# The instruction order of a hand-scheduled hybrid layer: both unit streams, the recurrence chains and some sixty single steps placed anew

## The chip, the cores and the metric

The kernel runs on the 8 cores of one Trainium2 chip. Every core computes 256 of the 2048 output rows and runs the same program, without talk between the cores. The metric is the device time of the slowest core in microseconds (us), as the median of several runs; lower is better. Five engines of a core work side by side, each on its own list of instructions in program order: TensorE (PE in the profile; PEld is its loading of weights), VectorE (DVE), ScalarE (ACT), GpSimd (POOL) and SyncE (SP), which here issues the DMAs.

## The reference

One decoder layer with two groups of heads on the same normalised input, and a last norm:

```python
h = rmsnorm(x, norm_w)
proj = h @ w_in                       # gq gk gv gz gb ga dq dk dvv dz
qkv = silu(causal_depthwise_conv([gq, gk, gv], conv_w))   # 4 taps
gq, gk = l2norm(gq), l2norm(gk)
beta, g = sigmoid(gb), -exp(a_log) * softplus(ga + dt_bias)
o_a = chunk_gated_delta_rule(gq, gk, gv, g, beta)         # 4 heads x 128
o_a = rmsnorm(o_a, gdn_norm_w) * silu(gz)
o_b = diff_attention(dq, dk, dvv, slopes, lam)            # 4 heads, causal, ALiBi
o_b = rmsnorm(o_b, diff_norm_w) * (1 - lam_init) * silu(dz)
x = x + concat(o_a, o_b) @ w_out
out = rmsnorm(x, final_norm_w)
```

The delta rule holds a 128x128 state per head and walks over the sequence: `v_new = u - w @ S`, `o = q_dec @ S + a_qk @ v_new`, `S = S * exp(gl) + k_dec.T @ v_new`, where `u` and `w` come from the inverse of a unit lower triangular matrix. The attention takes the softmax of two score maps, subtracts `lam` times the second from the first, and multiplies by V. The sequence has 2048 rows, the model 1024 columns.

## The kernel before

A core gets the sequence up to the end of its own 256 rows, padded in front to 2048, so that all cores do the same work: 16 tiles of 128 rows. Projections are three fp16 matmuls for one product (high by high, high by low, low by high), with `xTh`/`xTl` the high and low parts of the transposed input and `W` the two parts of up to four weights at a time.

The program is a list of **steps** with a kind, a head and an index. They are:

- **The x phase.** For each of 16 row tiles: `xq` loads x and takes its square sum on ACT (`Ys,xsm<-SC`), `xa` normalises on DVE (`vb`, L1617), `xb` makes 8 transposes on PE (L998), whose results ACT evicts to `xTh` and DVE to `xTl` (L1625), and `ba` makes 16 small matmuls for the gates (L1011 to L1014). Behind the last tile a chain of small steps makes the gates of all heads; `gate_g` and its neighbours wait on DVE's `sc` (L1571).
- **Weights.** `wl` loads one of 32 weights of 128 columns into the stage `wst`, `w` converts it to fp16 on ACT (`W<-wst`), and two steps `w_low` make its low halves on DVE (L1528). Of the first four weights (`w 0` to `w 3`) the first serves the K columns of head 0, the last its V columns. The same stage later carries w_out: `wol k` and `wo k`, k = 0 to 7, load a piece of 512 KB, convert it on ACT (`xTh<-wst`) and make the low part on DVE (`xTl<-wst`, L1528).
- **Projection units.** `conv h j` (K, V and q columns), `dk`, `dv`, `dq` and `z` of head h in 2 or 4 pieces each (L985), the bulk of PE's work. `tap` and `convb` filter and silu a conv unit on DVE (L1678, L1686, tile `Ck` for keys and `Cv` for values).
- **Gram and inverse.** `gram h g` makes the key products of four tiles (L1070), `grama` scales them (L1746, tile `A`), `gbm` makes the decays (POOL `A<-A,after` L1952, then four passes of ACT), `sub h half` inverts the 16x16 blocks in 33 small steps on POOL (L1977, L1980), `expand` spreads them, and levels `y` (L1117, L1121) and `z2` (L1137 to L1142) complete the inverse. `tk` and `tv` transpose keys and values (L1082).
- **Recurrence.** Per tile `s1` (S against keys, L1157, then DVE makes `Rt`, L1776), `s2` (L1171, then ACT evicts `vn`) and `s3` (L1180, then DVE updates `S`, L1793). The 16 tiles of a head are one chain in which each step needs the one before; `s1` of the last tiles also waits for ACT's `o1r`.
- **Attention.** `sc` makes scores (L1197), `ex` and `pr` are the two exponentials over 1920 keys and their row sums (ACT `SC,sm<-SC,sm,headc`), `prg` the scaled probabilities (ACT `SC<-SC,sm`), `pt` transposes (L1209), `pv` multiplies by V (L1222).
- **The end.** `on`, `ota`, `oa` and `obn`, `otb`, `ob` normalise, transpose and multiply by w_out (L1253) for the two groups of heads.

What sets the order is a set of tables at the top of the file. `main_units` (L187) lays out two streams of projection units, one of the delta heads and one of the attention heads, between the ends given in `DELTA` and `DIFF`, each unit moved by its entry of `UNIT_OFFSETS`. `chain_of` (L147) spreads the `y`, `z2`, `s1`, `s2`, `s3` steps of a head evenly between the two ends in `CHAINS`. `schedule` (L272) gives every other step the position of the step that it follows plus a distance from `LAG`, `SCORES` or `FIRST_WEIGHTS`, and adds the step's own entry of `OFFSETS`. One unit of position is one projection piece. The list of an engine is all steps in order of position plus the engine's shift for that kind:

```python
ORDER = {engine: [step for _, _, step in sorted((pos + shift.get(step[0], 0), n, step) for pos, n, step in PLACED)]
         for engine, shift in SHIFT.items()}
...
            for kind, *a in ORDER["tensor"]:
```

`build` (L531) walks that list for each of five engines and emits the instructions with their waits on semaphores, so an instruction that waits holds up all that stands behind it on its engine.

Of the kernel before, what the change touches and what calls it, by code (L numbers as in the profile page):

```python
# [98 lines left out]
LAG = {"gb_y": 0.486, "gb_gram": 4.905, "x_load": 1.519, "x_norm": 0.664, "x_step": 1.463, "ba": 1.839, "gates": 2.447,
       "w_load": 0.33, "w": 2.2, "tap": 0.612, "tap_step": 0.4, "silu": 2.5, "gb": -3.053, "gbm": 0.256, "gram": 1.33,  # L100
       "grama": 0.816, "gdump": 1.769, "gread": 5.055, "tv": 2.743, "sub": 4.203, "tput": 16.554, "tget": 21.423, "oq":
       4.089, "e2": 1.497, "gq": 4.809, "expand": 2.214, "ofin": 1.907, "sc": 1.0, "map": 4.133, "ex": 4.322, "pr":
       10.192, "prg": 11.623, "prg_step": 0.64, "pt": 14.3, "pt_step": 0.643, "pv": 17.799, "pvf": 19.095, "wol":
       -0.881, "oin": 6.604, "on": 1.025, "ota": 1.065, "oa": 5.961, "oa_step": 2.908, "obn": 1.456, "w_low": 0.93,
       "wo": 1.979, "wo_step": 2.304, "x_first": -3.0, "gates_gram": 7.2, "gates_gb": 5.826, "gram_step": 2.51,
       "gate_step": 1.0, "lam_in": 3.501, "full": 0.5}
SHIFT = {"tensor": {"s2": 0.152, "s1": 0.215},
         "scalar": {"prg": -1.27},
         "vector": {"convb": 0.175},
         "gpsimd": {"sub": 9.368, "gram": 2.117},  # L110
         "sync": {"xq": -0.034}}


OFFSETS = {("ba", 2): 0.79, ("ba", 3): 2.064, ("gbm", 1, 1): 1.818, ("gram", 0, 2): 0.775, ("grama", 0, 0): -0.258,
# [1976 lines left out]
```

How the kernel before makes its waits and increments, by code:

```python
        def wait(eng, s, value):  # L687
            if value > 0:
                eng.wait_ge(s, value)
# [53 lines left out]
        def pj_wait(pe, key):  # L744
            b, n = PJ_PLACES[key]
            if n:
                pe.wait_ge(*freed(PJ_BANKS[b][n - 1]))
# [11 lines left out]
        def turn_wait(pe, key):  # L760
            b, n = TURN_PLACES[key]
            if n:
                pe.wait_ge(*turn_freed(TURN_BANKS[b][n - 1]))
# [1 line left out]
        def sq_wait(pe, key):  # L766
            n = SQ_UNITS[key]
            if n == 0:
                pe.wait_ge(g_dve, GATE_PRODUCTS)
            elif SQ_KEYS[n - 1][0] == "gram":
                pe.wait_ge(a_ready, NG * SQ_KEYS[n - 1][1] + SQ_KEYS[n - 1][2] + 1)
            else:
                _, h, g, v = SQ_KEYS[n - 1]
                pe.wait_ge(y_sb, LEVELS * (NG * h + g) + v + 1)
# [29 lines left out]
        @block.sync  # L805
# [36 lines left out]
                elif kind == "wl":  # L842
                    (w,) = a
                    if w < NW - 1:
                        continue
                    wait(sp, w_lo, 2 * w if w >= NW else 2)
                    sp.dma_start(wst[:], first_weight(w)).then_inc(w_land, 16)
                elif kind == "gate_out":
                    sp.wait_ge(g_act, 4)
                    sp.dma_start(g_scr, gcs).then_inc(gc_out, 16)
                elif kind == "gb":
                    h, g = a
                    if (h, g) == (0, 0):
                        sp.wait_ge(gc_out, 16)
                        sp.wait_ge(g_act, 5)
                        sp.wait_ge(g_dve, LAMBDA_SUMS)
                    if h:
```

## Time and profile before

| | us |
|---|---|
| median of 3 runs (lowest to highest) | 785.17 (782.17 to 786.37) |
| the profiled execution's own time | 780.14 |
| its span on the slowest core (core 5); all cores | 778.3; 772.6 to 778.3 |
| busy: PE, DVE, ACT, POOL | 687.8, 467.7, 334.2, 214.6 |
| TensorE clock granted, mean of each core | 0.962 to 0.968 of full speed |

The profiled execution is one of its own, 5.0 us below the median; its span is 1.8 us shorter than its time, and that is the work before the first and behind the last instruction. A row of the timeline gives the start, the duration, the engine, the line, what is written and read, and, in brackets, how long the engine had stood idle before it and whose work ended that wait. A row of the waits sums those idle times for one line and one releaser. In a window's row the granted clock (PEclk) is the last figure but two: 1.00 is full speed, 2.4 GHz, and 0.50 would be a stretch at the lower level, 1.2 GHz, throughout.

### The profile page before, as it was taken

How to read it: one execution, taken by the hardware profiler on the slowest of the kernel's cores; microseconds unless marked ns; L12 is line 12 of the kernel's file. 1: busy time of each engine (PE TensorE's matmuls, PEld its weight loads, DVE VectorE, ACT ScalarE, POOL GpSimd, SP SyncE). 2: the span in 40 equal slices, each digit the busy share in tenths (PEclk: the TensorE clock that was granted, in tenths of full speed). 3: DMA queues.
4: the chain of work that ended last, by engine and by line, in shares of the span. 5: the costliest groups of instructions: out<-in, count | busy, mean ns of one | idle time of the engine just before them, and what ended most of it. 6: DMA issues, size and time to landing. Idle time of an engine off the chain costs nothing. (4 is left out here: it accounts for less than half of the span.)

```text
span 778.3 us, 17991 instructions; the slowest of 8 cores (772.6 to 778.3 us)
## 1 busy us (share of the span) xinstructions
PE 687.8 (88%) x6997; PEld 483.9 (62%) x6997; DVE 467.7 (60%) x1137; ACT 334.2 (43%) x775; POOL 214.6 (28%) x473
## 2 busy tenths in 40 slices
PE   1898889899899989999899999999997899868786
PEld 1866565576555755796576566975674586666552
DVE  2698584466977752745776743558854643546634
ACT  3665351346536432452642433534633333363511
POOL 1321036263115515201136144011245360101010
PEclk9998999999999999999999999999998999978698
DMA  7444020423111221310001222111101331210201
GB/s 252 142 136 147 3 85 20 109 69 75 57 33 44 60 69 35 76 43 18 30 18 59 56 64 48 56 43 33 29 27 43 80 79 56 83 55 1 96 28 54
DMA packets 46082, 48.86 MB, mean 63 GB/s; under 512 B 29040, under 2 KB 33840, under 8 KB 45872
## 3 DMA queue, kind: packets, MB, share of 16 engines
q1 hardware_dynamic: 45424, 47.08, 21.3%
q8 instruction: 56, 0.92, 0.5%
q10 hardware_dynamic: 576, 0.65, 0.3%
q14 instruction: 26, 0.21, 0.1%
HBM read 40.60 MB, written 7.11 MB: 61 GB/s over the span
## 5 line engine op out<-in xcount | busy, mean ns | idle before, releaser
L985 PE MATMUL bank<-xTh,W 128*128 128x512 f16 (+3 forms) x944 | 284.0, 361 | 5.0 <-DVE W L1528 4.9
L985 PE MATMUL bank<-xTl,W 128*128 128x512 f16 (+3 forms) x472 | 168.8, 360 | 0.0
L985 PEld LDWEIGHTS bank<-xTh,W 128*128 128x128 f16 x944 | 92.8, 100 | 86.5 <-issue 10.7
L985 PE MATMUL bank<-W,xTh 128*128 128x128 f16 x1280 | 117.5, 221 | 0.3 <-DVE kkv L1528 0.3
L985 PE MATMUL bank<-W,xTl 128*128 128x128 f16 x640 | 112.9, 221 | 0.0
L985 PEld LDWEIGHTS bank<-W,xTh 128*128 128x128 f16 x1280 | 100.3, 99 | 7.9 <-issue 5.8
L985 PEld LDWEIGHTS bank<-xTl,W 128*128 128x128 f16 x472 | 47.0, 99 | 29.1 <-issue 1.4
L985 PEld LDWEIGHTS bank<-W,xTl 128*128 128x128 f16 x640 | 63.4, 99 | 0.0
L1999 POOL TENSOR_TENSOR TU<-TC,block 128x256 f32<-128x256 f32 x32 | 25.9, 832 | 134.7 <-PE bank L1171 130.2
L1528 DVE SCALAR_TENSOR_TENSOR W<-wst,W 128x512 f16<-128x512 f32 x60 | 43.5, 730 | 16.4 <-ACT W L1260 16.3
L1528 DVE SCALAR_TENSOR_TENSOR kkv<-bank,kkv 128x512 f16<-128x512 f32 x32 | 22.0, 689 | 43.9 <-ACT kkv L1260 43.9
L1260 ACT ACTIVATE raw<-bank 128x512 f32<-128x512 f32 (+1 forms) x36 | 20.7, 574 | 60.4 <-PE bank L985 60.1
L1977 POOL TENSOR_TENSOR prod<-A,T 64x15 f32<-64x15 f32 (+7 forms) x120 | 44.0, 366 | 9.4
L1980 POOL TENSOR_TENSOR T<-T,prod 64x15 f32<-64x15 f32 (+7 forms) x120 | 42.5, 354 | 9.4
L1180 PE MATMUL bank<-vn,kd 128*128 128x128 f32 x120 | 27.4, 312 | 18.3 <-ACT vn L1260 18.2
L1822 DVE CUSTOM_DVE_ANT_0 SC<-bank,keys 128x512 f32<-128x512 f32 (+2 forms) x64 | 38.8, 635 | 6.4 <-PE bank L1197 6.3
L1260 ACT ACTIVATE vn<-bank 128x128 f32<-128x128 f32 x64 | 17.6, 275 | 54.6 <-PE bank L1171 54.4
L1958 POOL TENSOR_TENSOR nr<-nr,nhalf 128x4 f32<-128x4 f32 x16 | 16.8, 1051 | 87.7 <-DVE nr L1732 87.7
L1260 ACT ACTIVATE W<-wst 128x1024 f16<-128x1024 f32 x30 | 31.5, 1051 | 18.9 <-DMA wst<-in_w 18.9
L1678 DVE SCALAR_TENSOR_TENSOR Cv<-raw,cw,Cv 128x512 f32<-128x512 f32 x48 | 37.8, 787 | 1.0
L1763 DVE COPY_PREDICATED TU<-level,bank 128x512 f32<-128x512 uint8 x32 | 23.3, 728 | 24.7 <-PE bank L1139 24.6
L1678 DVE SCALAR_TENSOR_TENSOR Ck<-raw,cw,Ck 128x512 f32<-128x512 f32 x48 | 37.3, 778 | 1.1
(217 smaller groups left out, 1337.3 us busy)
## 6 DMA issues: line engine op xcount, KB each, us to landing
wst<-in_w SPq DMA_DIRECT2D x30, 512.0 KB, 3.8
SC<-in_x SPq DMA_DIRECT2D x16, 512.0 KB, 4.8
A<-g_scr SPq DMA_DIRECT2D x16, 256.0 KB, 3.7
a_scr<-A SPq DMA_DIRECT2D x16, 256.0 KB, 2.2
wst<-in_w_out SPq DMA_DIRECT2D x8, 512.0 KB, 3.8
keys<-in_c_keys SPq DMA_DIRECT2D x1, 1024.0 KB, 10.5
A<-a_scr SPq DMA_DIRECT2D x64, 8.0 KB
TC<-t_scr SPq DMA_DIRECT2D x16, 64.0 KB, 4.2
```

The lines of the kernel that those rows point to most:

```text
L985: mm = pe.matmul(dst, lhs, rhs, start=start, stop=stop)
L1180: pe.matmul(DS, kd[:, g % 2, j, :], vn[:], start=True, stop=True).then_inc(ds_mm, 1)
L1260: return nc.scalar.activation(out_, in_, func, **kw)
L1528: return dve.scalar_tensor_tensor(out=dst, in0=src, scalar=scale, in1=hi, op0=ALU.mult, op1=ALU.subtract)
L1678: op = dve.scalar_tensor_tensor(out=dst, in0=src, scalar=tap_w, in1=dst, op0=ALU.mult, op1=ALU.add)
L1763: dve.copy_predicated(TU[:, g % 2, :, :, :], level[:, v, :, :][:, :, None, :].to_broadcast([P, 2, GC, 64]), ZB[v % 2][:].rearrange("p (s c ...
L1822: dve.tensor_tensor_reduce(SC[:, m, cols], src[:, 0:front * P], keys[:, cols], 1.0, -3e38, ALU.add, ALU.max, sm[:, at + b:at + b + 1]).the ...
L1958: pool.tensor_tensor(nr2[:, h % 2, RT, at], nr2[:, h % 2, SSE, at], nhalf[:].to_broadcast([P, GC]), ALU.pow)\
L1977: pool.tensor_tensor(prod16[on, below, known], A16[on, below, k:k + 1].to_broadcast(shape), T16[on, k:k + 1, known].to_broadcast(shape), A ...
L1980: pool.tensor_tensor(T16[on, below, known], T16[on, below, known], prod16[on, below, known], ALU.add)\
L1999: op = pool.tensor_tensor(TU[:, g % 2, side, :, :].rearrange("p c (b j) -> p c b j", b=64 // BB), rows, mask, ALU.mult)
```

## The change

Only the tables change; functions, instructions and waits are the same. The table lines grow by ten, so a line of the kernel now stands ten lines further down. The two orders hold the same steps; on PE 366 of 748 steps stand at another place, most of them by one to four places, the `tv` transposes of heads 1 to 3 by six to eight, and some steps of head 3 by up to 13.

```diff
-DELTA = (None, (67.969, 111.101), (133.331, 178.538), (209.575, 252.241))
+DELTA = (None, (68.159, 111.15), (137.381, 177.96), (209.027, 253.584))
...
-DIFF = (None, (78.417, 139.498), (152.308, 215.972), (230.273, 283.793))
-CHAINS = ((58.813, 119.325), (122.524, 189.245), (192.684, 259.055), (259.405, 323.18))
-SCORES = (2.982, 2.809, 0.852, 1.866)
-FIRST_WEIGHTS = (-0.739, -0.6, 3.365, 8.917)
...
+DIFF = (None, (77.311, 139.382), (151.208, 211.936), (229.592, 283.479))
+CHAINS = ((58.813, 119.326), (122.393, 189.146), (192.595, 259.055), (255.798, 323.118))
+SCORES = (3.133, 0.893, 0.931, 1.788)
+FIRST_WEIGHTS = (-1.811, -0.498, 3.802, 11.516)
...
-       "wo": 1.979, "wo_step": 2.304, "x_first": -3.0, "gates_gram": 7.2, "gates_gb": 5.826, "gram_step": 2.51,
...
+       0.177, "wo_step": 2.864, "x_first": -2.745, "gates_gram": 6.645, "gates_gb": 5.874, "gram_step": 1.967,
```

`UNIT_OFFSETS` goes from 12 to 25 entries, `OFFSETS` from 32 to 57, and in `SHIFT` POOL's `gram` goes from 2.117 to 5.684. Three places of the order show what that does. Rows are instructions in the order of one engine; `x2` means two alike in a row.

**ACT in the x phase, around the fourth weight.** `W<-wst` is `w 3`; `xTh<-bank` evicts the transposes of a row tile; `Ys,xsm<-SC` is the square pass of a later tile; `th<-Ck` belongs to the first `convb`; `kkv<-bank` is a piece of `dk`. Before:

```order
L1260 ACTIVATE Ys,xsm<-SC 128x1024
L1260 ACTIVATE th<-Ck 128x512
L1260 ACTIVATE W<-wst 128x1024
L1260 ACTIVATE xTh<-bank5 128x4x128
L1260 ACTIVATE xTh<-bank6 128x4x128
L1260 ACTIVATE Ys,xsm<-SC 128x1024
L1260 ACTIVATE kkv<-bank1 128x512
L1260 ACTIVATE xTh<-bank2 128x4x128
```

And now:

```order
L1270 ACTIVATE th<-Ck 128x512
L1270 ACTIVATE Ys,xsm<-SC 128x1024
L1270 ACTIVATE xTh<-bank5 128x4x128
L1270 ACTIVATE xTh<-bank6 128x4x128
L1270 ACTIVATE Ys,xsm<-SC 128x1024
L1270 ACTIVATE kkv<-bank1 128x512
L1270 ACTIVATE xTh<-bank2 128x4x128
L1270 ACTIVATE xTh<-bank3 128x4x128
L1270 ACTIVATE Ys,xsm<-SC 128x1024
L1270 ACTIVATE W<-wst 128x1024
```

The conversion of `w 3` stood right behind `th<-Ck`; it now stands behind two more square passes, a `kkv` eviction and the evictions of two row tiles. On DVE its low halves move in the same way.

**PE in head 0, tile 7 of the recurrence.** `bank<-S,Ck` is `s1`, `bank<-Rt,UF` is `s2`, `bank<-Ys,TU` a level `z2`, `bank<-ident,Ck` the key transposes `tk`; the L985 rows are projection matmuls. Before:

```order
L985 MATMUL bank<-xTh,W 128x512
L1157 MATMUL bank<-S,Ck 128x128
L1171 MATMUL bank<-Rt,UF 128x128
L1142 MATMUL bank<-Ys,TU 64x64 x4
L1082 MATMUL bank<-ident,Ck 128x128 x4
L985 MATMUL bank<-xTh,W 128x512
```

And now:

```order
L1167 MATMUL bank<-S,Ck 128x128
L1152 MATMUL bank<-Ys,TU 64x64 x4
L1092 MATMUL bank<-ident,Ck 128x128 x4
L995 MATMUL bank<-xTh,W 128x512
...
L995 MATMUL bank<-xTh,W 128x512
L1181 MATMUL bank<-Rt,UF 128x128
L995 MATMUL bank<-xTh,W 128x512
```

Before, `s2` followed `s1` at once. Now the level, the key transposes and a run of projection matmuls stand between the two.

**ACT at the last pieces of w_out, head 3.** `xTh<-wst` is `wo`, `SC,sm<-SC,sm,headc` an exponential of the attention, `vn<-bank` the eviction behind `s2`, and `SC<-SC,sm` the probabilities `prg`. Before:

```order
L1260 ACTIVATE xTh<-wst 128x1024
L1260 ACTIVATE kkv<-bank 128x4x128
L1260 ACTIVATE UF<-TU 64x4x64 x2
L1260 ACTIVATE xTh<-wst 128x1024
L1260 ACTIVATE SC,sm<-SC,sm,headc 128x1920
L1260 ACTIVATE vn<-bank 128x128
L1260 ACTIVATE Ys<-bank 64x256
L1260 ACTIVATE SC<-SC,sm 128x512 x3
L1260 ACTIVATE kd<-bank,sc 128x128 x4
L1260 ACTIVATE SC<-SC,sm 128x384
```

And now:

```order
L1270 ACTIVATE vn<-bank 128x128
L1270 ACTIVATE xTh<-wst 128x1024
L1270 ACTIVATE Ys<-bank 64x256
L1270 ACTIVATE SC,sm<-SC,sm,headc 128x1920
L1270 ACTIVATE vn<-bank 128x128
L1270 ACTIVATE xTh<-wst 128x1024
L1270 ACTIVATE SC<-SC,sm 128x512
L1270 ACTIVATE kd<-bank,sc 128x128 x4
L1270 ACTIVATE SC<-SC,sm 128x512 x2
```

The last `wo` stood ahead of the second exponential and of the `vn` eviction behind it; it now stands behind both, and the probabilities follow it.

## Rows read from the trace of the kernel before

**Rows 1.** Page, the span and the busy time of each engine

```profile
span 778.3 us, 17991 instructions; the slowest of 8 cores (772.6 to 778.3 us)
...
PE 687.8 (88%) x6997; PEld 483.9 (62%) x6997; DVE 467.7 (60%) x1137; ACT 334.2 (43%) x775; POOL 214.6 (28%) x473
```

**Rows 2.** Windows by stage: us, busy (x) of PE PEld DVE ACT POOL, PEclk, DMA share, GB/s

```profile
0.00:107.00 107.00, 77.68 (x826) 57.87 (x827) 69.84 (x132) 54.45 (x110) 22.12 (x42) 0.95 0.43 134
107.00:580.00 473.00, 447.68 (x4644) 311.46 (x4643) 299.68 (x777) 208.99 (x502) 149.10 (x330) 1.00 0.18 49
...
690.00:707.00 17.00, 10.70 (x81) 9.07 (x81) 8.17 (x16) 10.36 (x21) 1.90 (x2) 0.60 0.05 21
```

**Rows 3.** Timeline of PE, 24 to 107 us: start, us, instruction, idle before and releaser

```profile
24.02 0.27 PE L985 MATMUL bank<-xTh,W 128*128 128x128 f16 x1 [3.05 <-DVE W L1528]
...
52.24 0.18 PE L1012 MATMUL bank<-A,xTh 128*128 128x16 f16 x1 [1.10 <-DVE xTl L1625]
...
68.64 1.09 PE L998 MATMUL bank<-ident,vb 128*128 128x128 f32 x8 [1.24 <-DVE vb L1617]
...
71.29 0.19 PE L1012 MATMUL bank<-A,xTh 128*128 128x16 f16 x1 [1.56 <-DVE xTl L1625]
...
74.25 1.91 PE L998 MATMUL bank<-ident,vb 128*128 128x128 f32 x8
...
90.07 0.43 PE L1020 MATMUL bank<-sc,osb 128*128 128x64 f32 x2 [3.25 <-DVE sc L1571]
```

**Rows 4.** Timeline of DVE, low halves of the fourth weight; then ACT, a square pass

```profile
49.70 1.28 DVE L1528 SCALAR_TENSOR_TENSOR W<-wst,W 128x512 f16<-128x512 f32 x2
...
51.75 1.07 ACT L1260 ACTIVATE Ys<-SC 128x1024 bf16<-128x1024 f32 x1
```

**Rows 5.** Waits of PE, 107 to 580 us: tile, line, releaser, sum, times, longest

```profile
PE bank L1180 <- ACT vn L1260: 5.0, 7, 1.2
PE bank L1070 <- DVE Ck L1686: 5.0, 8, 1.3
PE bank L1171 <- DVE Rt L1776: 2.6, 6, 1.0
PE bank L1137 <- ACT Ys L1260: 2.5, 2, 1.4
PE bank L1117 <- DVE A L1746: 1.7, 1, 1.7
PE bank L985 <- DVE W L1528: 0.9, 1, 0.9
```

**Rows 6.** Timeline of ACT, then PE, at the end of head 2

```profile
595.75 1.28 ACT L1260 ACTIVATE A<-A,sc 128x128 f32<-128x128 f32 x4 [5.43 <-POOL A L1952]
...
597.24 0.79 PE L1180 MATMUL bank<-vn,kd 128*128 128x128 f32 x2 [4.15 <-ACT vn L1260]
```

**Rows 7.** Tile `wst` on ACT: count, duration ns min/median/max, first and last start

```profile
L1260 ACT ACTIVATE xTh<-wst x8: 1049/1056/1058, 648.5 to 692.3; 128x1024 f16<-128x1024 f32 x8
```

**Rows 8.** Timeline of PE, head 3 from the last w_out piece on

```profile
695.54 0.80 PE L1180 MATMUL bank<-vn,kd 128*128 128x128 f32 x2 [4.76 <-ACT vn L1260]
...
707.61 1.90 PE L1222 MATMUL bank<-kkv,SC 128*128 128x128 f16 x31
...
717.90 0.49 PE L1157 MATMUL bank<-S,Ck 128*128 128x128 f32 x2 [0.56 <-DVE S L1793]
...
721.83 0.49 PE L1157 MATMUL bank<-S,Ck 128*128 128x128 f32 x2 [0.44 <-DVE S L1793]
...
746.87 0.80 PE L1157 MATMUL bank<-S,Ck 128*128 128x128 f32 x2 [0.46 <-ACT o1r L1260]
```

**Rows 9.** Windows of three block inversions on POOL, the last one head 3's first

```profile
244.76:262.53 17.77, 17.28 (x180) 11.79 (x181) 15.87 (x31) 9.07 (x18) 15.29 (x34) 1.00 0.16 49
...
300.02:311.87 11.85, 11.85 (x154) 7.64 (x152) 3.30 (x6) 2.98 (x8) 9.36 (x34) 1.00 0.20 51
...
578.85:594.22 15.37, 14.24 (x85) 8.33 (x84) 7.91 (x14) 3.81 (x11) 12.88 (x34) 1.00 0.23 73
```

More of the change, by code:

```diff
@@ L90 @@
               "dq dz k0 k1 v0 v1 k2 k3 v2 v3")
-DELTA = (None, (67.969, 111.101), (133.331, 178.538), (209.575, 252.241))
-UNIT_OFFSETS = {("dv", 1, 2): -1.793, ("conv", 2, 8): 2.058, ("dk", 1, 0): -0.664, ("dv", 2, 2): 0.475, ("conv", 2, 3): -2.563,
-                ("conv", 1, 6): 0.204, ("conv", 2, 6): -3.878, ("conv", 2, 4): -5.47, ("dk", 2, 1): -0.952, ("conv", 2, 7):
-                -0.271, ("conv", 3, 7): -1.086, ("conv", 1, 1): 2.101}
-DIFF = (None, (78.417, 139.498), (152.308, 215.972), (230.273, 283.793))
@@ L96 @@
-CHAINS = ((58.813, 119.325), (122.524, 189.245), (192.684, 259.055), (259.405, 323.18))
-SCORES = (2.982, 2.809, 0.852, 1.866)
-FIRST_WEIGHTS = (-0.739, -0.6, 3.365, 8.917)
[L99 to L104, printed above, removed]
-       "wo": 1.979, "wo_step": 2.304, "x_first": -3.0, "gates_gram": 7.2, "gates_gb": 5.826, "gram_step": 2.51,
-       "gate_step": 1.0, "lam_in": 3.501, "full": 0.5}
@@ L107 @@
[L107 to L114, printed above, removed]
[4 rows of a table removed]
-           -0.661, ("w_low", 20, 1): -1.628, ("w_low", 22, 1): -1.989, ("w_low", 9, 1): -0.622, ("xa", 0): -12.207, ("y",
-           0, 3, 0): -0.127, ("y", 2, 1, 1): -1.894, ("y", 2, 2, 2): 0.685, ("y", 2, 3, 0): -0.482}
+DELTA = (None, (68.159, 111.15), (137.381, 177.96), (209.027, 253.584))
@@ new lines @@
+UNIT_OFFSETS = {("dv", 1, 2): -1.151, ("conv", 2, 8): 2.058, ("dk", 1, 0): 2.909, ("dv", 2, 2): 0.475, ("conv", 2, 3): -1.364,
+                ("conv", 1, 6): 0.09, ("conv", 2, 6): -6.841, ("conv", 2, 4): -3.676, ("conv", 3, 3): 4.326, ("conv", 1, 8):
[4 rows of a table added]
+DIFF = (None, (77.311, 139.382), (151.208, 211.936), (229.592, 283.479))
+CHAINS = ((58.813, 119.326), (122.393, 189.146), (192.595, 259.055), (255.798, 323.118))
+SCORES = (3.133, 0.893, 0.931, 1.788)
+FIRST_WEIGHTS = (-1.811, -0.498, 3.802, 11.516)
@@ new lines @@
+LAG = {"gb_y": 0.5, "gb_gram": 4.655, "x_load": 1.5, "x_norm": 0.669, "x_step": 1.463, "ba": 2.234, "gates": 2.447,
+       "w_load": -0.082, "w": 2.2, "tap": 0.612, "tap_step": 0.4, "silu": 2.48, "gb": -2.828, "gbm": 0.409, "gram":
+       1.33, "grama": 0.816, "gdump": 2.277, "gread": 5.656, "tv": 5.423, "sub": 4.035, "tput": 18.411, "tget": 21.623,
+       "oq": 3.984, "e2": 0.177, "gq": 4.77, "expand": 1.67, "ofin": 1.338, "sc": 1.0, "map": 4.137, "ex": 4.322, "pr":
+       10.094, "prg": 11.6, "prg_step": 0.618, "pt": 14.3, "pt_step": 0.656, "pv": 17.799, "pvf": 19.556, "wol": -0.41,
+       "oin": 6.641, "on": 1.068, "ota": 1.182, "oa": 5.912, "oa_step": 2.884, "obn": 1.651, "w_low": 0.93, "wo":
+       0.177, "wo_step": 2.864, "x_first": -2.745, "gates_gram": 6.645, "gates_gb": 5.874, "gram_step": 1.967,
+       "gate_step": 0.887, "lam_in": 2.95, "full": 0.598}
@@ new lines @@
+SHIFT = {"tensor": {"s2": 0.152, "pv": 0.077, "s1": 0.215},
+         "scalar": {"prg": -1.27, "xb": -0.376, "tk": 0.09, "e2": 0.522, "full": 0.877, "pv": 0.338},
+         "vector": {"convb": 0.175, "dk": 0.497, "wo": 0.097, "gq": 0.086},
+         "gpsimd": {"sub": 9.368, "gram": 5.684},
+         "sync": {}}
+OFFSETS = {("ba", 3): 2.125, ("convb", 3, 0): -0.776, ("e2", 1): 3.018, ("gate_g",): 0.435, ("gq", 2): -0.761, ("gq", 3):
+           1.123, ("gram", 0, 1): 0.764, ("gram", 0, 2): 0.775, ("gram", 0, 3): 0.3, ("gram", 3, 1): 0.244, ("grama", 1,
[7 rows of a table added]
+           ("sc", 3, 0, 1): 0.292, ("sc", 3, 0, 2): 0.223, ("w_low", 0, 0): -7.968, ("w_low", 0, 1): -6.002, ("w_low", 1,
+           0): -3.695, ("w_low", 1, 1): -3.738, ("w_low", 17, 1): -0.661, ("w_low", 20, 1): -1.628, ("w_low", 28, 1):
+           -1.05, ("w_low", 3, 0): -0.888, ("w_low", 3, 1): -0.626, ("w_low", 8, 1): -0.45, ("w_low", 9, 1): -0.622, ("xa",
+           0): -63.19, ("xb", 0): -1.866, ("xb", 2): -0.217, ("xb", 3): -0.561, ("y", 0, 0, 1): 0.206, ("y", 0, 2, 0):
+           1.096, ("y", 0, 3, 0): -0.856, ("y", 2, 1, 1): -1.894, ("y", 2, 2, 2): 0.685}
```

15 rows, old and new, of tables (OFFSETS, UNIT_OFFSETS) are left out of this document.

## The prediction

> **What bounds the kernel now.** The page first: PE is busy 687.8 of 778.3 us, with the other engines far behind it [rows 1]. Its instructions don't change, so the time is that fixed work plus two things that an order can change: PE's idle time, and work done while the granted clock is at the lower level. The windows tell where these lie [rows 2]. In the x phase (0 to 107 us) PE is busy 77.68 of 107.00 us at a granted clock of 0.95. In the middle (107 to 580 us) it is busy 447.68 of 473.00 us at 1.00, so at most 25.3 us can be had there. Behind that the clock falls in places, worst from 690 to 707 us: 10.70 us busy of 17.00 at 0.60. So I went through PE's waits stage by stage, asked of each which step releases it, and looked in the new order at what now stands between the two.
>
> Predicted is a difference to the profiled execution, 780.1 us, whose span is 778.3. It stands 5.0 below the median of the runs, 785.2, so the forecast is that median less the sum.
>
> **T1, the x phase: -2.9 us.** The first weight's conversion and low halves now stand ahead of the early row tiles' low halves, and the wait of 3.05 us at 24.02 [rows 3] shortens. I count nothing for it, since the fourth weight soon takes it back: its conversion, which stood right behind the first silu, now stands behind the square pass that started at 51.75 and takes 1.07 [rows 4]; with some 1.05 of its own, as ACT takes for a piece of that shape [rows 7], it ends near 53.9, and its two low halves take 1.28 together [rows 4]. PE's V projection of head 0 followed the small matmuls of 52.24 [rows 3] at about 52.6, and now starts between 53.9 and 55.2: +1.3 to +2.6, I take +2.3, as low halves stand late in DVE's list too. A stop of that size can cost clock as well; the clock's whole loss in this stage is (1 - 0.95) x 107 = 5.4 us, and I add a third, +1.7. Against it, the waits of 1.24 at 68.64 and of 1.56 at 71.29 go, since projection pieces now stand ahead of both, and so does half of the clock's loss, -2.7: the slow stretch follows those waits, where eight transposes took 1.91 us at 74.25 against 1.09 at 68.64. Of the 3.25 at 90.07, where PE waits for the gates [rows 3], one piece of a key projection now covers 1.2. Sum: +2.3 + 1.7 - 1.2 - 1.6 - 2.7 - 1.2 = -2.7; with some 0.2 of the 1.10 at 52.24, -2.9. Bounds: +3.1 (the hole at its largest, and the waits come back elsewhere) and -6.9 (the hole is hidden by the early start).
>
> **T2, the middle: -9 us.** By rows [rows 5], each step with what stands behind its releaser in the new order:
> - s3 behind ACT's `vn`, 5.0 in 7: at five of the seven places a projection piece now stands between s2 and s3; one new bare place comes in head 0. -3.4.
> - gram behind DVE's `Ck`, 5.0 in 8: the first gram of a head keeps its 1.3; two others are covered. -1.5.
> - s2 behind `Rt`, 2.6 in 6: places like the one shown of head 0, tile 7, where s2 moves behind a run of projection matmuls. -1.6, two new bare ones counted.
> - z2 behind ACT's `Ys`, 2.5 in 2: the larger stays, -0.5. y behind `A`, 1.7 in 1: goes, -1.7. A projection behind its weight `W`, 0.9 in 1: goes, -0.9, as the low halves move ahead on DVE. On SP the loads, dumps and reads change places with neighbours; that one row is all that PE waits for a weight in these 473 us, so each comes with time to spare, and I cost SP's moves at nothing (a weight later by over a unit would show in that row).
> - The other ten rows of that view hold 25.3 - 17.7 = 7.6; the places among them that get a projection piece as cover are worth about a quarter, -1.9.
>
> That is 11.5. An order that moves 366 steps also makes places that I can't see bare before; the new ones that I found were some 0.5 to 1 each, so I take off 2.5: -9. Bounds: -13, and -3 if most of what goes comes back.
>
> **T3, the end of head 2: 0.** The 4.15 us that PE waits at 597.24 hang on ACT, which waits 5.43 for POOL's `A` [rows 6], which stands behind the block inversion. The new order permutes sub, gram and gbm of head 3 there, but the inversion's steps still stand ahead of that `A`, and take 15.37 [rows 9] from a start that hardly moves. The wait stays.
>
> **T4, w_out and head 3's attention: -4.5 us.** The eight pieces share one stage and come at (692.3 - 648.5)/7 = 6.3 us apart [rows 7], and ACT's part of each is 1.05. The last one held the second exponential and a `vn` behind it: s3 waited 4.76 at 695.54, with the clock low behind it, and pv came at 707.61 [rows 8]. Now both stand ahead of that piece, and recurrence tiles 6 and 7 of head 3 stand some 7 us sooner in PE's list, so that 4.76 goes. What is late next is the probabilities: they stand right behind the last piece, whose start the loop still sets (692.3, less T1 and T2), so transposes and pv can start at best as long after it as now. PE then does the tiles' work earlier, in holes that it had, and behind the last piece less is left. I put pv 4.6 us sooner than 707.61 against the loop, near 703: the recurrence steps and levels that stood between transposes and pv are done by then. Less 0.1 for new waits on the DVE half of the last pieces: -4.5. Bounds: 0 (the probabilities bind alone) and -9 (4.76 and all that the clock loses in that stage, 0.4 x 10.70 = 4.3).
>
> **T5, the tail: -0.5.** The w_out matmul of the first half now stands ahead of the last recurrence tile and covers the wait of 0.46 at 746.87 [rows 8]. The matmuls behind it keep their length.
>
> Sum: -2.9 - 9 + 0 - 4.5 - 0.5 = -16.9, so 780.1 becomes 763.2, and the median 785.2 becomes **768.3 us**. By the bounds of T1, T2 and T4 taken half way, -10 to -21.
>
> **A rule weighed.** One block inversion took 17.77 us with DVE busy 15.87 of them, another 11.85 with DVE busy 3.30 [rows 9]: POOL's steps get slower beside a busy DVE. The Trainium skill ("SBUF — State Buffer", section "SBUF: two separate sides") says that the port pair that VectorE and GpSimd share is an exclusive lock, and whichever comes second waits for the whole instruction. The trace agrees in direction. By rows, as a rival: the inversion of head 3, now ahead of a gram that it stood behind, meets a DVE as busy as the first of these windows and takes 17.77 instead of its 15.37. It stands on POOL ahead of the `A` of T3, so T3 would be +2.4 instead of 0, and the sum -14.5.
>
> **The rivals.**
> - *More goes than I count* (0.12). T1's hole is hidden and T2 and T4 reach toward their bounds: -22 to -25, 760 to 763. For it: no wait in T2 is longer than 1.7, and one projection piece covers it. Against: PE would be almost gap-free.
> - *The port lock* (0.10): +2.4 on T3, 770.7. For it the spread of these windows; against, DVE has almost the same steps beside it there, and was busy 7.91 of 15.37 us.
> - *Waits only move* (0.18). Half of T2 (-4.5), T4 0, T1 +1.5: -3, so 782. For it: the probabilities still follow the last piece of w_out.
> - *A ring at the w_out loop, slower* (0.10). DVE makes the low part of each piece, and its list is in order: a low part now stands behind a recurrence update `S` or `Rt`, that waits for PE, PE waits for `vn`, and `vn` stands on ACT behind the next piece, which needs the stage that the low part frees. Each turn of the loop would then take a recurrence turn longer, 721.83 - 717.90 = 3.9 us [rows 8]. Over six turns that is +23.4 less T1 and T2, -11.9: +11.5, so 796.7. It decides from (11.9 + 3.9)/6 = 2.6 us a turn, where the total turns slower by over half a per cent. Against: in the new order the updates that stand ahead of a low part belong to tiles whose `vn` stands ahead of the piece.
>
> **How the numbers follow.** The forecast (-10 to -21) has 0.50, so 764 to 775. With the rivals' 0.12, 0.10, 0.18 and 0.10 that makes 1. The range that holds eight in ten leaves out the slower rival and the far end of what more could go and of what could come back: **760 to 784**. Half a per cent, 3.9 us, is about what a measurement of this kernel can tell from no change: faster means below 781.2, slower above 789.1. Faster: 0.50 + 0.12 + 0.10 and a third of the moving waits, 0.06: **0.78**. Same: the rest of those, 0.11 or so: **0.11**. Slower: the ring, and a trace of the moving waits: **0.11**.
>
> **What would show it.** In the profile after, right: PE's idle time from 107 us to the end of head 2 falls from 25.3 to some 16; the wait for `vn` near 695 is gone and pv starts about 16 us before 707.61; the wait of about 4 us for POOL at the end of head 2 stays; the V projection of head 0 starts after 53.9 with a stop in front of it. Wrong, if the middle's idle time stays above 21 us, with other lines in the table of waits; if pv follows the last piece of w_out by as much as before, 15 us from its start; if the w_out pieces stand further apart than 6.3 us, which would be the ring; or if the inversion of head 3 takes over 17 us, which would be the lock.

## The result and the profile after

The changed kernel took 761.06 us in the median of four runs against 784.76 us for the kernel before on the same chip. One of the four, 800.5 us, was in a slow state in which the cores of one die get a lower clock; all ratios here are of runs outside that state. This ratio is 0.969 (95% interval 0.966 to 0.972), so the change is 24 us faster, or 22 to 27. Timed again later beside other kernels, it had the ratio 0.971 (0.969 to 0.973). The forecast was 768.3 in a range of 760 to 784: the direction is right and the size 7 us short.

The page of the profile after, the span and busy times:

```profile
span 756.6 us, 17991 instructions; the slowest of 8 cores (747.7 to 756.6 us)
...
PE 682.3 (90%) x6997; PEld 482.1 (64%) x6997; DVE 465.1 (61%) x1137; ACT 334.4 (44%) x775; POOL 211.0 (28%) x473
```

The windows of the stages that answer to [rows 2], with the same columns; each is cut at the same step as before:

```profile
0.00:105.30 105.30, 77.00 (x826) 56.94 (x827) 69.64 (x132) 54.30 (x110) 20.73 (x41) 0.94 0.44 137
105.30:567.20 461.90, 445.24 (x4643) 311.54 (x4641) 297.46 (x776) 209.54 (x502) 149.72 (x333) 1.00 0.20 50
...
674.40:687.60 13.20, 10.56 (x87) 8.96 (x87) 7.71 (x16) 8.02 (x18) 1.40 (x2) 0.61 0.15 40
```

The x phase is as long as it was. In the middle PE does the same work in 11 us less: on this core idle time falls from 25.3 to 16.7 us. The waits of PE in that middle, to be laid beside [rows 5]:

```profile
PE bank L1080 <- DVE Ck L1696: 3.4, 5, 1.3
PE bank L1190 <- ACT vn L1270: 3.3, 4, 2.2
...
PE bank L1127 <- POOL TU L2009: 1.5, 2, 0.8
PE bank L1167 <- DVE S L1800: 1.4, 1, 1.4
...
PE bank L1181 <- DVE Rt L1786: 0.7, 1, 0.7
PE bank L1147 <- ACT Ys L1270: 0.5, 1, 0.5
```

The rows for `A` (1.7) and for a weight (0.9) are gone; `Rt` fell from 2.6 to 0.7, `Ys` from 2.5 to 0.5, `vn` from 5.0 to 3.3. POOL's `TU` grew from 0.2 to 1.5, and what PE waits for the state `S` from 1.0 to 2.9, of which the row shown is the longest.

One core's profile can mislead here, since the slowest core is another one from run to run. So a second reading helps: all eight cores of a profiled execution, each from the start of one step on PE to the start of the next named, averaged; a spread is the standard deviation over the cores. Stages: **a** to the first projection, **b** to the small gate matmuls of the last row tile, **c** to the second gram, **d** to the state product (`s3`) of tile 11 of head 2, **e** to the last piece of head 3's second `dv`, **f** to PV of head 3's first half, **g** to the last w_out matmuls.

| us, mean of eight cores | a | b | c | d | e | f | g | span, mean | longest |
|---|---|---|---|---|---|---|---|---|---|
| before | 24.2 | 55.7 | 23.2 | 481.9 | 58.3 | 60.5 | 62.3 | 774.9 | 778.3 |
| after | 22.3 | 60.8 | 20.4 | 468.3 | 57.0 | 55.3 | 60.3 | 753.1 | 756.6 |
| after, timed again | 22.2 | 60.4 | 20.5 | 468.9 | 56.9 | 54.3 | 60.0 | 752.1 | 757.4 |

The means of a stage repeat within about 1 us. In a to d PE does the same steps in both orders; at the later borders some steps change sides, which, at their length in the kernel before, takes 0.7 us of work out of f and 0.4 out of g and puts 1.1 into e. Against the mean of the two timings after, the forecast's T1 is a to c: +0.3 us, not -2.9. T2 is d: -13.3, not -9. T3 with what follows it is e: -1.4. T4 is f: -5.7, and -4.5 was said. T5 is g: -2.1, not -0.5.

### The profile page after: what moved, and what is told of

Same layout as the page of the kernel before. It is cut to its first block and busy times, and to the rows that moved or that the text cites. A ratio compares the mean times of both kernels' runs of the same rounds, so it can differ in the third digit from the quotient of the medians.

```text
span 756.6 us, 17991 instructions; the slowest of 8 cores (747.7 to 756.6 us)
## 1 busy us (share of the span) xinstructions
PE 682.3 (90%) x6997; PEld 482.1 (64%) x6997; DVE 465.1 (61%) x1137; ACT 334.4 (44%) x775; POOL 211.0 (28%) x473
## 3 DMA queue, kind: packets, MB, share of 16 engines
q1 hardware_dynamic: 45424, 47.08, 22.3%
## 5 line engine op out<-in xcount | busy, mean ns | idle before, releaser
L1538 DVE SCALAR_TENSOR_TENSOR W<-wst,W 128x512 f16<-128x512 f32 x60 | 41.6, 709 | 15.0 <-ACT W L1270 14.9
L1987 POOL TENSOR_TENSOR prod<-A,T 64x15 f32<-64x15 f32 (+7 forms) x120 | 40.9, 341 | 9.4
L1990 POOL TENSOR_TENSOR T<-T,prod 64x15 f32<-64x15 f32 (+7 forms) x120 | 40.9, 341 | 9.4
L1270 ACT ACTIVATE vn<-bank 128x128 f32<-128x128 f32 x64 | 17.6, 275 | 55.2 <-PE bank L1181 54.9
L1167 PE MATMUL bank<-S,Ck 128*128 128x128 f32 x120 | 27.8, 315 | 12.0 <-DVE S L1803 6.6
L1773 DVE COPY_PREDICATED TU<-level,bank 128x512 f32<-128x512 uint8 x32 | 23.3, 728 | 24.1 <-PE bank L1149 23.9
L1270 ACT ACTIVATE SC<-SC,sm,headc 128x1920 f32<-128x1920 f32 (+1 forms) x16 | 32.6, 2038 | 11.9 <-DVE sm L1846 11.8
L1962 POOL TENSOR_TENSOR A<-A,after 128x512 f32<-128x512 f32 x16 | 21.4, 1348 | 56.4 <-DMA A<-g_scr 56.4
```

The lines of the kernel that those rows point to most:

```text
L1167: pe.matmul(KS, ck(h, i), S[:], start=True, stop=True).then_inc(ks_mm, 1)
L1270: return nc.scalar.activation(out_, in_, func, **kw)
L1538: return dve.scalar_tensor_tensor(out=dst, in0=src, scalar=scale, in1=hi, op0=ALU.mult, op1=ALU.subtract)
L1773: dve.copy_predicated(TU[:, g % 2, :, :, :], level[:, v, :, :][:, :, None, :].to_broadcast([P, 2, GC, 64]), ZB[v % 2][:].rearrange("p (s c ...
L1962: pool.tensor_tensor(blk, blk, after[:, None, :].to_broadcast([P, GC, P]), ALU.add).then_inc(gbm_s, 1)
L1987: pool.tensor_tensor(prod16[on, below, known], A16[on, below, k:k + 1].to_broadcast(shape), T16[on, k:k + 1, known].to_broadcast(shape), A ...
```

## The experiments

Each edit stands in the table section of the file unless the diff shows another place.

### The change again, for its ratio beside the others

> The change as it is, timed beside the three that follow, so that each has its own ratio on the same chip. Expected: the ratio to the kernel before that the first timing gave, 0.969 (0.966 to 0.972), near 760.5 us.

Ratio 0.971 (0.969 to 0.973), 757.97 us in the median against 781.03. This is the value that the next ones are read against.

### The fourth weight put back (w3_back)

In the changed kernel PE stops for this weight, as forecast, and goes on 0.3 us behind the 53.9 to 55.2 of the forecast (DVE, then PE):

```profile
54.08 1.29 DVE L1538 SCALAR_TENSOR_TENSOR W<-wst,W 128x512 f16<-128x512 f32 x2 [1.46 <-ACT W L1270]
...
55.48 0.58 PE L995 MATMUL bank<-xTh,W 128*128 128x512 f16 x1 [4.09 <-issue]
55.86 0.63 PE L995 MATMUL bank<-xTl,W 128*128 128x512 f16 x1
56.28 1.06 PE L995 MATMUL bank<-xTh,W 128*128 128x512 f16 x2
```

The weight's two low halves end on DVE at 55.37, and PE goes on at 55.48. Its brackets give 4.09 us idle (`issue`: the trace names no releaser for that wait), on every core, and the next rows are slow: 0.63 us for a 128x512 matmul, where the same rows of before take 0.38.

```diff
+FIRST_WEIGHTS = (-1.811, -0.498, 3.802, 8.917); [OFFSETS.pop(("w_low", 3, p)) for p in range(2)]
```

> The changed kernel with the fourth weight's load, conversion and two low halves alone put back behind the first silu. In the changed kernel PE stops 4.1 us for this weight at 55.5 us and then runs 6.8 us at half clock. Theory H (the hole is paid): PE is the bound of the x phase, so most of 4.1 + 3.4 us comes back, -4 to -7.5 us against the changed kernel, 753 to 757 us, and the gates come that much sooner. Rival R (the row tiles set the pace): the last row tile's transposes stood at 79.7 us in the kernel before and at 79.6 us in the changed one, with the hole or without; the small waits for the normalised tiles and their low halves come back in the hole's place (1.1 + 1.2 + 1.6 and a slow stretch near 71 us, as before), so within 1 us of the changed kernel, 759.5 to 761.5 us.

Ratio 0.968 (0.966 to 0.970): 2 us better than the change, with intervals that overlap. Stage b fell from 60.4 to 58.7 in the mean, but its spread over the cores went from 0.3 to 2.3 us: 56.1 to 56.3 us on three of them, 61.0 and 62.6 on the longest two. Neither theory is right as put: without the stop three cores gain 4 us and two gain nothing. What they meet in its place, on ACT of core 0:

```profile
70.03 1.06 ACT L1270 ACTIVATE Ys<-SC 128x1024 bf16<-128x1024 f32 x1 [7.26 <-DMA SC<-in_x]
```

An x tile lands late. Each of the eight cores has one such wait here, from 2.2 to 7.3 us; in the changed kernel none has, for by the end of the stop the tile is there. SP's queue on that core (start, time in the queue):

```profile
52.13 0.43 SPq L848 DMA_DIRECT2D after<-in_c_after  x1
...
57.40 0.44 SPq L848 DMA_DIRECT2D A<-in_lambda_k  x1
57.88 4.56 SPq L842 DMA_DIRECT2D SC<-in_x  x3
```

Eleven small loads of constants stand ahead of x tiles 13 to 15, some 0.47 us apart, 5.7 us together. That is only a part of the delay. Tile 13, issued at 57.88, landed at 70.01, 12.1 us later; on core 3, the one with the shortest wait, it took 7.5 us, where the x tiles issued from 30 to 50 us took 3.5 to 4 on both. The last loads ahead of it, four short rows copied to all partitions (32 KB each), were themselves slow to land: 5.3 to 11.4 us on core 0. So the time in the queue is about the same on these two cores, and what differs is the landing.

### The constants behind the last x tile (x_late)

```diff
-                    if i == NT - 4:
+                    if i == NT - 1:
                         for dst, src in late:
```

> The kernel w3_back with one line more: the eleven late constants, which SP issues behind x tile 12 and ahead of tiles 13 to 15, now stand behind tile 15, ahead of the keys. In w3_back the cores with the longest x phase show ACT waiting 7.3 and 5.1 us for an x load near 70 us, others show nothing. Theory D (the last x loads, behind those constants in SP's queue, set the end of the x phase on the slow cores, and that is why the hole cost so little and its removal gave so little): the wait goes, the cores come together, and the stretch from the first projection to the last row tile's gate products falls from 56 to 62.6 us on all cores to 55 to 57: -3 to -5 us on the slowest core against w3_back, 752 to 754 us. Rival C (the loads are slow because the cores share memory, wherever they stand in the queue): the wait comes at another tile, within 1 us of w3_back.

Ratio 0.961 (0.957 to 0.964), 5 us better than w3_back by the ratios. Stage b is 55.6 us in the mean with a spread of 0.5, and no core waits for an x load any more. On core 0 the last three x tiles land 4.1 to 5.1 us after their issue. The cause stands: those loads set the end of the x phase, on some cores by as much as the stop, and that hid the stop. Whether by their 5.7 us in the queue or by their slow landing was not tested apart; this edit takes away both. Moving the weight pays in full only once the loads are out of the way: 60.4 to 55.6.

### The same line in the kernel before (before_late)

```diff
-                    if i == NT - 4:
+                    if i == NT - 1:
                         for dst, src in late:
```

> The kernel before with one line changed: the eleven late constants behind x tile 15 in SP's queue, as in x_late. In x_late the stretch from the first projection to the last gate products of the row tiles fell from 56 to 62 us to 55 to 56.5 on all cores. Theory D (the queue place of those constants costs the slow cores their x tiles in any kernel): in the kernel before this stretch is 54.4 to 59.7 us by core; it falls to 54.4 to 55.5 on all, and the slowest core gains 2 to 4 us: 778 to 780 at a median of 782. Rival V (it pays only where the fourth weight comes early and the loads are asked for sooner; the weight stands early in both): none that leaves the time within 1 us but a new wait on the constants themselves, which then land some 6 us later, ahead of the decays.

Ratio 0.996 (0.994 to 0.998), 3 us. Stage b went from 54.4 to 59.7 us by core to 53.9 to 55.2. In the kernel before every core has such a wait, of 0.5 to 3.0 us; with the line changed none has one. On core 5, the slowest, it is this row of ACT, which stands ahead of the wait at 68.64 in [rows 3]:

```profile
65.20 1.06 ACT L1260 ACTIVATE Ys<-SC 128x1024 bf16<-128x1024 f32 x1 [2.51 <-DMA SC<-in_x]
```

Theory D holds here too.

The Trainium skill ("DMA: Bandwidth & Descriptors", section "Rules for kernel authors") advises to merge many small transfers, since below 64 KB overhead is most of what one pays. The rows agree in that `block<-in_c_block`, 32 KB, kept SP's queue as long as `id<-in_c_id`, 128 KB: 0.43 us. Merging them was not run.

### The last w_out piece alone, in the kernel before (before_wo7)

```diff
+OFFSETS[("wo", 7)] = 2.95
```

> The kernel before with one step moved: the conversion and the low half of the last w_out piece stand behind the second exponential, the eviction of tile 6 and, on DVE, the row sums and the state update, as in the changed order; nothing else of the change. Theory L (the 4.76 us wait at 695.5 is that piece's, and goes with it): the exponential starts at 690.3 instead of 693.3, the eviction ends near 692.6 instead of 695.5, the piece follows, and the probabilities start near 694 instead of 695.75: -2 to -3 us, 781.8 to 782.8 at a median of 784.8, and PV 2 to 3 us sooner against the piece's start. Rival M (the gain of that stage needs the recurrence ahead): the wait shrinks by 3 us but PE has as much to do behind the piece, so PV and the end move by under 1 us.

Ratio 0.9975 (0.996 to 0.999): 2 us, the lower end of theory L. The rows show the step as it was meant, ACT first, then PE:

```profile
689.37 1.99 ACT L1260 ACTIVATE SC<-SC,sm,headc 128x1920 f32<-128x1920 f32 x1
...
691.36 0.26 ACT L1260 ACTIVATE vn<-bank 128x128 f32<-128x128 f32 x1
...
691.78 1.05 ACT L1260 ACTIVATE xTh<-wst 128x1024 f16<-128x1024 f32 x1
692.73 0.72 ACT L1260 ACTIVATE SC<-SC,sm 128x512 f32<-128x512 f32 x1
```

```profile
691.67 0.80 PE L1180 MATMUL bank<-vn,kd 128*128 128x128 f32 x2 [1.82 <-ACT vn L1260]
```

The wait of 4.76 in [rows 8] is 1.82 now, and stage f fell by 2.3 us, from 60.5 to 58.2.

### Head 3's chain alone, in the kernel before (before_chain3)

```diff
+CHAINS = (*CHAINS[:3], (255.798, 323.118))
```

> The kernel before with head 3's recurrence chain alone at the changed positions (its first step 3.6 places sooner): tile 6's eviction now stands ahead of the last w_out piece on ACT, but the second exponential and the probabilities still behind it; streams, distances and single steps as before. Theory E (T4's gain is the recurrence standing ahead, so that less is left behind the piece): the 4.76 us wait goes, the probabilities start where they did, tiles 6 and 7 and a level are done by then, and PV comes 3 to 5 us sooner: -3 to -5 us, 777 to 779 at a median of 782 for the kernel before. Rival P (the probabilities bind): PV within 1 us of the kernel before, the wait only moves to the transposes. A loss ahead of it is possible in either case, since the unit stream of before was placed for the old chain: up to +2 us from head 3's first tiles on.

Ratio 1.008 (1.004 to 1.011): 6 us slower. Stage e grew from 58.3 to 61.0, but 1.9 us of that are steps of head 3 that now stand ahead of f; the loss feared ahead of it is the rest. Stage f, where the gain was to be, stayed at 60.4 against 60.5, though 1.5 us of work had left it. Within f the state product of tile 6 came 5.6 us sooner, that of tile 7 only 2.5, and the transposes began 1.7 us later. Behind it g grew from 62.3 to 64.7, with 25.2 us of it at the lower clock where it was 17.5. So in the old streams the recurrence standing ahead is worth nothing by itself; theory E falls. PE then waits at the transposes and at PV:

```profile
708.08 0.63 PE L1209 MATMUL bank<-ident,SC 128*128 128x128 f32 x4 [0.51 <-DVE SC L1862]
...
711.44 0.73 PE L1222 MATMUL bank<-kkv,SC 128*128 128x128 f16 x10 [0.95 <-DVE SC L1862]
```

### The w_out distances back, in the changed kernel (wo_back)

```diff
+LAG |= {"wol": -0.881, "wo": 1.979, "wo_step": 2.304}
```

> The changed kernel with the three distances of the w_out pieces (first load, load to conversion, from piece to piece) as before, all else as changed: on ACT the last piece stands ahead of the second exponential again, on DVE its low half ahead of tile 6's state update. Theory W (head 3's gain needs both: the recurrence ahead of the pieces and the pieces behind the exponentials; alone the recurrence gave nothing in before_chain3, the last piece 2.5 us in before_wo7): the exponential waits for the last piece, PE for the state of tile 6 by 3 us or more, and from the last dv of the second unit to PV it takes 57.5 to 59.5 us, in place of 54.3 in the changed kernel and 60.5 before: +3 to +5 us, 761 to 763 at a changed kernel of 758. Rival B (the pieces' place is worth nothing once the recurrence and the single steps are as changed): within 1 us of the changed kernel.

Ratio 0.978 (0.975 to 0.980): 5.5 us slower than the change. Stage f is 59.9 us, against 54.3 to 55.3 in the change and 60.5 before: nearly all of that stage's gain is gone. The chain can be read across three engines, ACT, DVE and PE:

```profile
679.59 1.06 ACT L1270 ACTIVATE xTh<-wst 128x1024 f16<-128x1024 f32 x1 [2.51 <-DMA wst<-in_w_out]
...
680.82 1.98 ACT L1270 ACTIVATE SC<-SC,sm,headc 128x1920 f32<-128x1920 f32 x1
```

```profile
680.68 1.23 DVE L1538 SCALAR_TENSOR_TENSOR xTl<-wst,xTh 128x1024 f16<-128x1024 f32 x1 [3.86 <-ACT xTh L1270]
681.82 0.34 DVE L1803 SCALAR_TENSOR_TENSOR S<-S,sc,bank 128x128 f32<-128x128 f32 x1
```

```profile
682.22 0.79 PE L1167 MATMUL bank<-S,Ck 128*128 128x128 f32 x2 [4.43 <-DVE S L1803]
```

The piece lands at 679.6; its low half stands on DVE ahead of the state update, which has nothing to do with it and starts at 681.8; PE, idle for 4.43 us, goes on at 682.2. The second exponential starts behind the piece too, at 680.8. Theory W holds, a little beyond its numbers: with the chain ahead, it is the place of the pieces that decides. It is akin to the forecast's slower rival, since DVE's list ties the recurrence to the pieces, but the other way round: there a low half waits behind an update, here the update waits behind a low half.

### The last piece still later (wo7_late, wo7_later)

In the changed kernel this is the order on ACT around the last piece:

```profile
673.02 1.98 ACT L1270 ACTIVATE SC<-SC,sm,headc 128x1920 f32<-128x1920 f32 x1
...
677.59 1.06 ACT L1270 ACTIVATE xTh<-wst 128x1024 f16<-128x1024 f32 x1 [1.30 <-DMA wst<-in_w_out]
678.55 0.71 ACT L1270 ACTIVATE SC<-SC,sm 128x512 f32<-128x512 f32 x1
```

The exponential ended 2.6 us ahead of the piece, and the probabilities followed the piece. PV started at 687.6, 10.0 us behind the piece's start, where it was 15.3 before.

```diff
+OFFSETS[("wo", 7)] = 2.4
```

> The changed kernel with one step moved: the conversion of the last w_out piece stands behind the four probability passes of head 3's first half on ACT, and its low half behind the state update of tile 7 and two probability steps on DVE. Theory P (the probabilities bind behind the last piece, as the prediction has it): in the changed kernel they start at 678.6 us, right behind that piece, while the second exponential ends at 675.0 and its sums at 675.6; so they start near 676.5, the wait of 1.7 us for the state at 681.3 goes, and PV comes 2 us sooner: -2 us, 758.5. Rival Q (the recurrence binds, each tile waiting for its update): PE's transposes stand behind tile 8's first step, which waits for the state; then -0.5 us or less. Rival S: the last piece is late for the w_out matmuls of the end: it starts near 680 instead of 677.6 and these start at 725, so no loss from that is expected by either.

Ratio 0.972 (0.971 to 0.974): no gain, if anything 1 to 2 us lost, and theory P misses. Counted from the start of f, the transposes began 1.8 us sooner in the means over the cores, but stage f grew to 56.9. DVE, then PE:

```profile
680.37 1.22 DVE L1538 SCALAR_TENSOR_TENSOR xTl<-wst,xTh 128x1024 f16<-128x1024 f32 x1 [1.30 <-ACT xTh L1270]
681.52 1.27 DVE L1864 SCALAR_TENSOR_TENSOR SC<-SC,sm 128x512 f32<-128x512 f32 x2
682.71 0.34 DVE L1786 SCALAR_TENSOR_TENSOR Rt<-bank,nr,vb 128x128 f32<-128x128 f32 x1
```

```profile
683.11 0.80 PE L1181 MATMUL bank<-Rt,UF 128*128 128x128 f32 x2 [2.71 <-DVE Rt L1786]
```

On DVE the low half stood in the midst of the probabilities, waiting for ACT, which did the piece only behind them. One offset moves a step on every engine, and what is late enough for ACT was too early for DVE.

```diff
+OFFSETS[("wo", 7)] = 4.1
```

> The changed kernel with the last w_out piece moved once more: on ACT behind the four probability passes and the level's eviction as in wo7_late, on DVE now also behind the remaining two probability steps and tile 8's update. In wo7_late DVE stood still for 1.3 us for the piece, which ACT did only behind the probabilities, and the second half of the probabilities and tile 8's update stood behind it; the transposes began 1.8 us sooner and ended no sooner. Theory P (probabilities bind, and the DVE place spoilt wo7_late): the transposes begin as in wo7_late, no wait of 2.7 us for tile 8's update in their midst, PV 2 us sooner than in the changed kernel, the time -1.5 to -2 us, 756 to 757 at the changed kernel's 758. Rival Q (behind the piece it is the chain of the recurrence with its five handovers a tile that sets PV's start): PV within 0.5 us of the changed kernel's.

Ratio 0.969 (0.966 to 0.973), stage f 54.4: not told apart from the change. The low half now delayed the transposes' own evictions:

```profile
680.53 1.12 PE L1219 MATMUL bank<-ident,SC 128*128 128x128 f32 x7 [1.56 <-DVE SC L1872]
```

Theory P predicted PV 2 us sooner and it came no sooner, so rival Q's number held; but its reason is not shown, since the wait named here is again that of the piece. The last run below puts it behind PV.

### Single steps back, streams back (single_back, units_back)

For single_back the entries of `s1`, `s2`, `s3` and `y` in `OFFSETS` are those of before; for units_back `DELTA`, `DIFF` and `UNIT_OFFSETS` are:

```diff
+OFFSETS = {k: v for k, v in OFFSETS.items() if k[0] not in ("s1", "s2", "s3", "y")} | {('s1', 1, 14): 0.206, ('s1', 3, 13): 0.66,
...
+DELTA, DIFF, UNIT_OFFSETS = (None, (67.969, 111.101), (133.331, 178.538), (209.575, 252.241)), (None, (78.417, 139.498),
...
```

> The changed kernel with the single-step offsets of the recurrence and of the levels (s1, s2, s3 and y, all heads) as before; streams, chains, distances and all other offsets as changed. In heads 0 to 2 this leaves nine places at which a step stands directly behind the one that it needs, against six in the changed kernel and eight in the kernel before. Theory S (what the middle gained is covered waits, each worth its idle time and the pipeline's draining): three more bare places, 0.7 to 1.2 us each, +2 to +4 us, some of it in head 3; 760 to 762 us, and the waits stand in the table at those places. Rival U (the streams carry it): under +1 us.

Ratio 0.985 (0.981 to 0.988): 11 us slower than the change, where 2 to 4 was expected. Stage d is 474.7, +6; f +3.4, g +2.2. One projection piece of 1.3 us has moved behind d's end, so on equal work d is +7.4. The sign and the place are theory S's, the size is not: counting only the steps that stand directly behind the one that they need left out those with a short cover. The waits of PE from 107 to 580 us in that kernel:

```profile
PE bank L1181 <- DVE Rt L1786: 5.6, 9, 1.1
PE bank L1190 <- ACT vn L1270: 5.0, 6, 2.2
```

`Rt` stands at nine places with 5.6 us, against one with 0.7 in the change and six with 2.6 before: without the single steps the new streams are worse for that handover than the old order was.

> The changed kernel with both unit streams as before (the ends of the delta and attention streams and the offsets of units); chains, distances and single steps as changed. Seven bare places against six. Theory S: the single steps and distances carry most of the middle's gain, so +0.5 to +2 us, 758.5 to 760 us. Rival U (the streams carry it, since they decide which projection piece stands in which gap): +4 us or more, 762 and up.

Ratio 0.976 (0.973 to 0.979): 4 us slower. d +2, e +1.4, f +1.8. That is the lower end of rival U's number. Single steps and streams are each worth more than theory S gave them. Taken back one at a time they cost 11 and 4 us of the 24, and in stage d 7.4 and 2 of its 13. They were not taken back together, so how the rest of d divides among chains, distances, the other single offsets and what the parts do for each other is not shown.

### What the runs pointed to (best1)

On the slowest core of the changed kernel another wait stands out, first POOL, then PE:

```profile
318.81 0.73 POOL L2026 TENSOR_TENSOR E<-E,upto 128x256 f32<-128x256 f32 x1 [8.95 <-DMA E<-g_scr]
```

```profile
316.00 0.49 PE L1167 MATMUL bank<-S,Ck 128*128 128x128 f32 x2 [1.38 <-DVE S L1800]
...
324.19 0.80 PE L1190 MATMUL bank<-vn,kd 128*128 128x128 f32 x2 [2.19 <-ACT vn L1270]
```

POOL makes the decays of head 1 from `E`, ACT's exponential follows, and `vn` stands behind that. From tile 15 of head 0 to tile 7 of head 1 it took 96.2 us on one core and 101.3 on the longest.

```diff
+OFFSETS[("wo", 7)] = 7.8; SHIFT["sync"]["e2"] = -4
...
-                    if i == NT - 4:
+                    if i == NT - 1:
                         for dst, src in late:
```

(and the weight as in w3_back)

> x_late (the changed kernel, the fourth weight put back, the late constants behind the last x tile) with two steps more: the last w_out piece behind the four transposes and PV of head 3's first half, and the read of the decay rows E two to four places earlier in SP's queue for every head, ahead of the reads of the inverse. In the changed kernel POOL waits for E by 9.0 us on the slowest core and 5.8 on others, ACT's second exponential of head 1 stands behind what it makes, and PE stops 2.2 us at 324 us on the cores where it is late, at half clock then. Theory T (each of the two is worth its wait): the stretch from tile 15 of head 0 to tile 7 of head 1 is 96.5 us on all cores and not up to 101, -3 us on the slowest core; PV 1.5 to 2 us sooner against the changed kernel's; together -4 us against x_late's ratio of 0.961, 0.955 to 0.957. Rival (the slowest core is another one each time, and the stretches don't add): 0.959 to 0.961.

Ratio 0.962 (0.957 to 0.966), not told apart from x_late's 0.961: theory T's number is missed by the time, and the rival's is the nearer. Both beat the change, by 0.9 to 1.0% against its 0.971. By stages each part does most of what it should: the stretch named is 96.3 to 97.3 us on all eight cores, f is 53.4 us against 54.7 in x_late and 54.8 in the change (1.5 to 2 less was expected), and the mean span is 745.9 against 747.7. So with the piece out of the way PV comes 1.3 us sooner; what it waits for then is not shown.

## Why the prediction was right or wrong, point by point

- **T1 failed.** "-2.9" was +0.3. Its mechanism was there (the stop at 55.48 for the fourth weight, the gates sooner), and its terms were mis-sized. The stop and its clock were put at 2.3 + 1.7 = 4.0. Measured, the stop is 4.1 us on every core, and the time at the lower clock in stage b rose from 0.9 to 7.2 us in the mean, of which half is lost: 3.1. Against it, the wait of 1.56 at 71.29 did go on all cores. But the wait of 1.24 at 68.64 stood on three cores only, and the slow stretch behind it, the forecast's -2.7, on core 5 alone: most of what was to come back was that core's own, from an x tile that landed late (before_late). So stage b grew by 4.9. The earlier start was counted at nothing and gave 1.9 (a). The stretch with the gates gave 2.8 (c), where 1.2 was put: on core 5 their wait fell from 3.25 [rows 3] to 1.57 us. "SP's moves at nothing" was worked out for the weights of the middle; SP's queue in the x phase was not looked at, and that is where a limit was in both kernels, open in the one (before_late) and hidden behind the stop in the other (w3_back, x_late).
- **T2 held in kind, 4 us short.** The covers, that is other work of PE put where a wait was, came as read from the order: `Rt`, `A`, `W`, `Ys` and `Ck` went as forecast or further. Averaged over the cores idle time fell by 10.4 us (23.9 to 13.5 us in waits of over 0.25 us, 34.5 of them before and 22 now), and `vn` by some 3.5 where 3.4 was worked out; on core 5, whose rows the forecast had used, `vn` fell by 1.7, and the other rows, put at -1.9, grew by about 1. Of the 11.5 worked out, 2.5 had been taken off again for places unseen, which was too much. The other 2.9 us of stage d are not idle time in such waits. The steps are the same, and the clock explains 0.5 of them at most (3.4 us of d at the lower clock before, 2.5 to 3.0 now). That they are the stops' own cost can't be shown: single_back has some 30 waits and, on equal work, none of these 2.9 us back. This stays open.
- **T3 held.** The wait stayed, on the same releaser, ACT and then PE of the profile after:

```profile
582.23 1.28 ACT L1270 ACTIVATE A<-A,sc 128x128 f32<-128x128 f32 x4 [4.72 <-POOL A L1962]
...
583.72 0.80 PE L1190 MATMUL bank<-vn,kd 128*128 128x128 f32 x2 [3.17 <-ACT vn L1270]
```

  It is 1 us shorter than in [rows 6]. The port lock, as a rival, did not come: head 3's first inversion took 14.5 us, not 17.8, with DVE busy for 7.4 of them (7.91 of 15.37 before). What the Trainium skill says in "SBUF — State Buffer", section "SBUF: two separate sides", that VectorE and GpSimd lock each other out of a shared pair of ports, is not contradicted by that, since DVE was no busier beside it; no run here tested it by itself.
- **T4 was right in size (-5.7 for -4.5), and its working was half wrong.** The step that failed is the cause: "the recurrence steps and levels that stood between transposes and pv are done by then". Alone, in the old streams, it gave nothing (before_chain3). The piece behind the exponential gave 2.3 us alone (before_wo7), and the stage loses 5 us of its 5.7 when the pieces go back (wo_back). The probabilities did follow the last piece, and PV came 10.0 us after its start, where the forecast had 703 - 692.3 = 10.7. Of the 5.7, 0.7 is work that left the stage, and its time at the lower clock fell from 15.4 to 11.0 us, worth 2.2; the sum had no term for either. So the size is in part luck.
- **T5 was too small.** -2.1 in g. All of it comes back with the old single steps (single_back, +2.2), so it is more than the one wait of 0.46 that was costed; 0.4 of it is a step that moved into f.
- **Of the rivals** none came as a whole. The time is that of "more goes than I count" (0.12; 760 to 763), and T2 reached its bound of -13; but T1's hole, which that rival has hidden, was not. The ring did not come: the w_out pieces stand (677.6 - 634.5)/7 = 6.2 us apart. "Waits only move" is what before_chain3 does.
- **The sum.** The inner range of -10 to -21 does not follow from the bounds named: taken half way they give -9 to -23. The -24 measured lies outside both and near the low end of 760 to 784. A miss of 3 us in T1 was outweighed by four terms that were each too small by 1 to 4.
